# Finer waits in the pool mixer, gating norms inside the gating mixer, earlier weight loads and a second bank for the last norms

**Trace summary.** One profiled execution on the slowest core, in us unless ns is written; L12 is line 12 of the kernel. 1 busy time (PEld: TensorE's weight loads), 2 busy tenths in 40 slices (PEclk: granted clock), 3 DMA queues, 4 the chain that ended last, 5 costly groups with the idle time before them and its releaser, 6 DMA issues.

```text
span 1324.2 us, 23177 instructions; the slowest of 8 cores (1314.7 to 1324.2 us)
## 1 busy us (share of the span) xinstructions
PE 1252.3 (95%) x7520; PEld 672.0 (51%) x7520; DVE 768.6 (58%) x1478; ACT 587.1 (44%) x1092; POOL 144.3 (11%) x168
## 2 busy tenths in 40 slices
PE   2879999999999999998999999899999999999996
PEld 0435555555555555544444555455545555554543
DVE  3476865545444554559688777564545454454576
ACT  3448433333333333365444566533333333333375
POOL 2100000000000000054331331000000000000041
PEclk9989999999999999999999999899999999999998
DMA  9998667526353533311100008511213030200025
GB/s 203 211 214 141 103 82 132 86 44 104 50 94 52 93 63 66 65 33 33 32 1 1 1 1 144 112 32 33 44 22 65 1 64 16 49 1 0 1 79 193
DMA packets 20961, 91.43 MB, mean 69 GB/s; under 512 B 2752, under 2 KB 7152, under 8 KB 12768
## 3 DMA queue, kind: packets, MB, share of 16 engines
q0 software_dynamic: 11664, 76.52, 33.1%
q1 hardware_dynamic: 9184, 13.43, 3.2%
HBM read 145.95 MB, written 11.01 MB: 119 GB/s over the span
## 4 chain that ended last, share of the span: by engine, by line
PE 85%; DMA 5%; DVE 5%; issue 3%; ACT 2%; POOL 1%; DVEq 0%; ACTq 0%; SPq 0%; POOLq 0%
PE ps L427 34%; PE ps L447 34%; PE ps L498 4%; DMA ring<-w_pack 4%; PE ps L484 4%; PE ps L408 3%; PE ps L522 2%; PE ps L347 1%; PE ps L358 1%; DVE hT_sb L1050 1%; DMA arena<-ln_b 1%; DVE xT_sb L1324 1%; DVE xT_sb L1159 1%; POOL sq L1655 1%; PE ps L509 1%
## 5 line engine op out<-in xcount | busy, mean ns | idle before, releaser
L1159 DVE SCALAR_TENSOR_TENSOR xT_sb<-ps,modT,xT_sb 128x512 f32<-128x512 f32 (+3 forms) x688 | 434.8, 638 | 427.1 <-PE ps L447 400.5
L447 PE MATMUL ps<-arena,ring 128*128 128x384 bf16 (+3 forms) x2624 | 524.1, 344 | 11.9 <-ACT arena L831 7.7
L427 PE MATMUL ps<-hT_sb,ring 128*128 128x384 bf16 (+2 forms) x2592 | 527.6, 348 | 4.8 <-DMA ring<-w_pack 2.9
L831 ACT ACTIVATE arena<-ps 128x384 bf16<-128x384 f32 (+3 forms) x324 | 170.7, 528 | 496.5 <-PE ps L427 496.5
L447 PEld LDWEIGHTS ps<-arena,ring 128*128 128x128 bf16 x2624 | 254.0, 98 | 230.3 <-issue 17.3
L427 PEld LDWEIGHTS ps<-hT_sb,ring 128*128 128x128 bf16 x2592 | 252.8, 99 | 225.0 <-issue 11.9
L837 ACT ACTIVATE arena<-arena 128x384 bf16<-128x384 bf16 (+3 forms) x324 | 182.0, 562 | 29.2 <-ACT arena L831 0.7
L780 ACT ACTIVATE sq<-xT_sb 128x384 bf16<-128x384 f32 (+5 forms) x216 | 106.6, 530 | 72.3 <-DVE xT_sb L1159 29.4
L1635 POOL DMA_DIRECT2D ring<-w_pack x62 | 34.2, 554 | 869.9 <-PE ps L358 334.1
L1655 POOL TENSOR_TENSOR sq<-sq 128x384 f32<-128x384 f32 (+3 forms) x70 | 81.1, 1158 | 180.3 <-ACT sq L780 174.1
L484 PE MATMUL ps<-hT_sb,ring 128*128 128x384 bf16 (+1 forms) x320 | 65.1, 350 | 0.1
(11 more groups left out here) (104 smaller groups left out, 578.3 us busy)
## 6 DMA issues: line engine op xcount, KB each, us to landing
ring<-w_pack POOLq DMA_DIRECT2D x62, 1024.0 KB, 10.4
xT_sb<-x_pack POOLq DMA_DIRECT2D x3, 1536.0 KB, 37.7
xT_sb<-x_pack POOLq DMA_DIRECT2D x2, 2048.0 KB, 34.1
y_pack<-xT_sb SPq DMA_DIRECT2D x8, 512.0 KB, 2.9
y_pack<-xT_sb SPq DMA_DIRECT2D x8, 384.0 KB, 2.6
ring<-w_pool POOLq DMA_DIRECT2D x1, 1024.0 KB, 32.1
y_pack<-xT_sb SPq DMA_DIRECT2D x4, 256.0 KB, 3.8
arena<-sp_pack POOLq DMA_DIRECT2D x1, 736.0 KB, 17.4
```

Of the source, the lines that this page charges most:

```text
L427: ins = pe.matmul(p[:, 0:n], pv(key, 512)[:, dc, fc * 128:(fc + 1) * 128], hT[:, dc, c0:c0 + n], start=(dc == 0), stop=(dc == 7))
L447: ins = pe.matmul(p[:, 0:w], pv(key, 1024)[:, fc, dco * 128:(dco + 1) * 128], av[:, fc, a0:a0 + w], start=(fc == 0), stop=(fc == 3))
L831: act.activation(out=av, in_=ps[book.get(("bank", "up", l, b, g, fc), 0)][:, 0:n], func=AF.Relu).then_inc(relu_d.up(l, b, g, fc), 1)
L1159: dve.scalar_tensor_tensor(out=xs, in0=p[:, 0:n], scalar=mcol(l, vG, dco), in1=xs, op0=ALU.mult, op1=ALU.add).then_inc(x_d.up(*name), 1)
```

**Starting point.**

| what | value |
|---|---|
| time, median of 3 runs | 1325.84 us (1324.16 to 1479.43) |
| time of the profiled execution | 1325.81 us |
| span of its slowest core; all cores | 1324.2 us; 1314.7 to 1324.2 us |
| PE (TensorE matmul) busy | 1252.3 us (95%) |
| DVE (VectorE) busy | 768.6 us (58%) |
| ACT (ScalarE) busy | 587.1 us (44%) |
| POOL (GpSimd) busy | 144.3 us (11%) |
| PE in the chain that ended last | 85% |
| L1050, DVE, product with the root (the norms' `z`) | 48 times, 44.3 us, 975 ns each |
| L1655, POOL, sum of squares | 70 times, 81.1 us, 1158 ns each |

**Reference program.**

```python
def pool_mixer(h, buf, pos0, w_pool, pool_scale):
    ...
    for gi, w in enumerate(POOL_WINDOWS):              # 2, 4, 8, 16
        sl = slice(gi * POOL_GROUP, (gi + 1) * POOL_GROUP)
        ...
        means.append((hi[:, :, sl] - lo) / cnt)
    d = (mean - h.astype(jnp.float32)).astype(h.dtype)
    y = jnp.einsum('blgc,gcd->blgd', d, w_pool).reshape(B, L, D)
    ...
def sgu_mixer(h, w_in, b_in, ln_g, ln_b, w_sp, b_sp, w_out):
    z = jax.nn.gelu(h @ w_in + b_in, approximate=False)
    u, v = jnp.split(z, 2, axis=-1)
    v = layer_norm(v, ln_g, ln_b)
    ...
    mixed = jnp.einsum('gts,bnsgc->bntgc', w_eff, vc) + b_sp.T[None, None, :, :, None]
    y = (u * mixed) @ w_out
    ...
def channel_mlp(h, w1, w2):
    a = jax.nn.relu(h @ w1)
    return (a * a) @ w2

def trunk(...):
    for i in range(DEPTH):                             # 2
        sh1, sc1, g1, sh2, sc2, g2 = ada_modulation(c, w_ada[i], b_ada[i])
        h = modulate(x, norm_g[i, 0], sh1, sc1)
        y = pool_mixer(...) if i % 2 == 0 else sgu_mixer(...)
        x = x + g1 * y
        h = modulate(x, norm_g[i, 1], sh2, sc2)
        x = x + g2 * channel_mlp(h, mlp_w1[i], mlp_w2[i])
    return rms_norm(x, final_g), ...
```

**Change tried.** In the pool mixer, the matmuls of a channel group wait for that group's quarter of the norm instead of for all four quarters; VectorE's order is rearranged around it (`xpm`, `z("m1")`, `xpm(4, ...)`, the history's steps). The norms g2, g3 and g4 are taken inside the gating mixer: their squares, roots, products and modulations stand between the mixer's own work. The first two weight pieces of the second MLP are issued by GpSimd before the last group's value tiles instead of behind them. For the last MLP block the rotation has six banks, and the norms f1 and f0 use bank 6 while f4 and f2 keep bank 7.

```diff
 # TensorE
         def next_bank(name, freed, *key):
             b = turn[0]
-            turn[0] = (b + 1) % 7
+            turn[0] = (b + 1) % nturn[0]
...
         def stat(tag):
-            if tag in ("f3", "fr"):
+            if tag in ("f1", "f0"):
+                book[("bank", "st", tag)] = 6
+                p = bank(6, y_d, tag, 3 if tag == "f0" else 7)
+            elif tag in ("f3", "fr"):
...
         def pm(g, dco):
-                pe.wait_ge(z_d.h, z_d.at("p%d" % g, 3))
+            if oc == 0:
+                pe.wait_ge(z_d.h, z_d.at("p%d" % g, gi))
...
-                    if b == 7 and (g, i) in ((2, 3), (4, 0)):
-                        stat("g%d" % (g // 2 - 1))
+                    if b == 7 and (g, i) in ((2, 3), (3, 3)):
+                        stat("g%d" % (g - 2))
...
-            if (kind, i) == (0, 1):
-                stat("g2")
-            if (kind, i) == (0, 5):
-                stat("g3")
         for tt in range(3):
             gv(0, tt, 0)
             gv(0, tt, 1)
+            if tt == 1:
+                stat("g2")
...
-                    if g > 1 and i == 3:
+                    if g > 1 and i == 6:
                         stat("n%d" % (g - 2))
...
-                    if (g, i) == (1, 9):
-                        stat("g4")
             gv(g, nt - 1, 0)
             gv(g, nt - 1, 1)
+            if g < 3:
+                stat("g%d" % (g + 2))
             for d in range(8):
                 ot(g - 1, d)
...
+            if (b, g) == (7, 4):
+                turn[0], nturn[0] = turn[0] % 6, 6
...
 # ScalarE
         for fc in range(8):
             gelu_u(0, fc)
-            if fc == 3:
-                root("g3")
+            sq("g2", fc)
         for tt in range(3):
             gelu_v(0, tt)
+            if tt == 1:
+                root("g2")
         for g in range(1, 5):
             for fc in range(8):
                 gelu_u(g, fc)
-                if g == 1:
-                    sq("g4", fc)
-                if g > 1 and fc == 3:
+                if g > 1 and fc < 2:
+                    sq("n%d" % (g - 2), fc + 6)
+                if g > 2:
+                    aff("n%d" % (g - 3), fc)
+                if g < 3 and fc > 1:
+                    sq("g%d" % (g + 2), *((0, 1), (2, 3), (4,), (5,), (6,), (7,))[fc - 2])
+                if g > 1 and fc == 6:
                     root("n%d" % (g - 2))
...
 # VectorE
-        z("m1", 1, 2, 3)
+        z("m1", 1)
+        xpm(2, 2)
+        z("m1", 2)
+        xpm(2, 3)
+        z("m1", 3)
...
-        xdn(0, 7, 4, 0, 1, 2)
-        z("g2", 0, 1, 2, 3)
-        aff("g2", *range(8))
-        xdn(0, 7, 4, 3, 4, 5)
-        z("g3", 0, 1, 2, 3)
-        xdn(0, 7, 4, 6, 7)
-        aff("g3", *range(8))
+        xdn(0, 7, 4, *range(8))
         vtile(0, 0)
...
         vnorm(0, 2)
+        z("g2", 0, 1, 2, 3)
...
-            xot(g - 1, *range(8))
+            for d in range(8):
+                xot(g - 1, d)
+                if g < 4 and d < 4:
+                    aff("g%d" % (g + 1), 2 * d, 2 * d + 1)
+                if g < 3 and 4 <= d:
+                    z("g%d" % (g + 2), d - 4)
...
 # GpSimd
         for g in range(1, 5):
-            if g == 1:
-                add("g4", *range(1, 8))
+            if g < 3:
+                add("g%d" % (g + 2), *range(1, 8))
+            if g == 4:
+                load(*PIECES[47:49])
             for tt in range(GR[g][1] // 128):
                 lnr(g, tt)
             if g < 4:
                 add("n%d" % (g - 1), *range(1, 8))
-        load(*PIECES[47:])
+        load(*PIECES[49:])
```

More of the change, by code:

```diff
@@ L238, in cols @@
         return GR[int(tag[1])]
-    SUMMED = ("g0", "g1", "g2", "g3", "g4", "n0", "n1", "n2", "f4", "f1")
+    SUMMED = ("g0", "g1", "g2", "g3", "n0", "g4", "n1", "n2", "f4", "f1")
     INBANK = SUMMED + ("f2", "f0", "f3", "fr")
@@ L306, in tensor @@
         held = [None] * 8
-        turn = [0]
+        turn, nturn = [0], [7]
         def bank(b, freed, *key):
@@ L726, in build @@
     TILES = [(g, tt) for g in range(5) for tt in range(GR[g][1] // 128)]
-    VTURN = TILES[:7] + ["smod"] + TILES[7:]
+    VTURN = TILES[:11] + ["smod"] + TILES[11:]
     def vslot(who):
@@ L959, in scalar @@
                 both(0, b, g, fc)
-                if b == 7 and (g, fc) in ((2, 3), (4, 0)):
-                    root("g%d" % (g // 2 - 1))
-                if b == 7 and g and fc:
+                if b == 7 and (g, fc) in ((2, 3), (3, 3)):
+                    root("g%d" % (g - 2))
+                if b == 7 and g in (1, 2) and fc:
                     sq("g%d" % (g - 1), 2 * fc - 2, 2 * fc - 1)
-                if b == 7 and g > 1 and fc == 0:
+                if b == 7 and g in (2, 3) and fc == 0:
                     sq("g%d" % (g - 2), 6, 7)
-        root("g2")
-        sq("g3", 6, 7)
         for fc in range(8):
             gelu_u(0, fc)
-            if fc == 3:
-                root("g3")
+            sq("g2", fc)
         for tt in range(3):
             gelu_v(0, tt)
+            if tt == 1:
+                root("g2")
         for g in range(1, 5):
@@ L983, in scalar @@
                 gelu_v(g, tt)
[L984 to L989, removed]
+            if g < 3:
+                root("g%d" % (g + 2))
+            if g == 4:
+                aff("n2", *range(8))
+            sq("n%d" % (g - 1), *range(8 if g == 4 else 6))
         both(1, 0, 0, *range(4))
@@ L1189, in smod @@
                 if tag == "g4":
-                    dve.wait_ge(vn_d.h, vn_d.at(*TILES[5]))
+                    dve.wait_ge(vn_d.h, vn_d.at(*TILES[9]))
                 if tag == "n4":
@@ L1408, in vector @@
         xpm(2, 1)
-        z("m1", 1, 2, 3)
+        z("m1", 1)
[3 more added lines that the diff above has]
+        z("m1", 3)
         aff("m1", 1, 3)
-        xpm(2, 2)
         ada_all(0, 7)
-        xpm(2, 3)
         aff("m0", 5, 7)
@@ L1433, in vector @@
         psum(4, 2)
+        xpm(4, 0)
         xdn(0, 0, 0, 0, 1, 2)
@@ L1438, in vector @@
         xdn(0, 0, 0, 4, 5)
-        xpm(4, 0)
         dve.wait_ge(zl_d.h, zl_d.at("z"))
         dve.tensor_tensor(out=zl, in0=zl, in1=bcast(modT[:, 0, 1, 0, 0:1], [NSEQ, 8], [0, 16]), op=ALU.mult).then_inc(zl_d.up("a"), 1)
-        xdn(0, 0, 0, 6)
+        xdn(0, 0, 0, 6, 7)
         z("m3", 0, 1, 2, 3)
+        xpm(4, 1, 2)
         aff("m3", 1, 3, 5, 7)
-        xpm(4, 1)
-        xdn(0, 0, 0, 7)
-        xpm(4, *range(2, 8))
+        xpm(4, *range(3, 8))
         xdn(0, 0, 1, 0, 1, 2, 3)
@@ L1462, in vector @@
         xdn(0, 0, 3, 4)
+        xdn(0, 0, 3, 5)
         hist("c")
-        xdn(0, 0, 3, 5)
+        xdn(0, 0, 3, 6)
         hist(2)
-        xdn(0, 0, 3, 6)
+        xdn(0, 0, 3, 7)
+        xdn(0, 0, 4, 0)
         hist(4)
-        xdn(0, 0, 3, 7)
+        xdn(0, 0, 4, 1)
         hist(8)
@@ L1471, in vector @@
         for gi in range(4):
-            xdn(0, 0, 4, gi)
+            xdn(0, 0, 4, gi + 2)
             histd(gi)
-        xdn(0, 0, 4, 4, 5, 6)
+        xdn(0, 0, 4, 6)
         spx()
@@ L1538, in vector @@
                         mixu(g - 1, i - 1)
-                    if g > 1 and 3 <= i < 7:
-                        z("n%d" % (g - 2), i - 3)
+                    if g > 1 and i in (4, 5, 6):
+                        z("n%d" % (g - 2), *((0,), (1, 2), (3,))[i - 4])
                 elif i >= 8:
@@ L1548, in vector @@
             vnorm(g, nt - 1)
-            if g == 1:
-                z("g4", 0, 1, 2, 3)
-                smod(1, 0, 0)
-            xot(g - 1, *range(8))
[L1553 to L1556, removed]
+            for d in range(8):
[4 more added lines that the diff above has]
+                    z("g%d" % (g + 2), d - 4)
+                if g == 2 and d == 7:
+                    smod(1, 0, 0)
+                    smod(1, 0, 1)
+                    smod(1, 0, 2)
         for cc in range(8):
@@ L1686, in gpsimd @@
         add("g1", *range(1, 8))
+        load(("out", 1, 0))
         add("g2", *range(1, 7))
-        load(("out", 1, 0))
+        load(("out", 1, 1))
         add("g2", 7)
-        add("g3", *range(1, 8))
-        load(("out", 1, 1))
         for tt in range(3):
```

**Estimate beforehand.** TensorE was taken to set the time, busy for 95% of the span; only its idle time and slow clock could be won back. 4 + 5 + 7 + 1.5 = 17.5 us gave 1308 us, range 1299 to 1318 us.

**Outcome.** Faster: a run takes 1.4% less time than it did.

The changed kernel takes 0.9862 of the time before, with a 95% interval of 0.9817 to 0.9907: faster, by about 18.3 us of 1326. The profiled execution took 1307.59 us, against 1325.81 us before. Some executions had the cores of a die at a lower clock than the rest and are left out of all comparisons here; of the changed kernel 1307.59 and 1308.54 us remain.

What follows compares the result with a forecast made beforehand.

Steps and rivals of the forecast that it cites:

- a finer wait in the pool mixer: Pool mixer: waits per channel group win back most of TensorE's 4.55 us pause for a norm's last quarter; counted 4 us.
- the gating norms: Gating mixer's entry and g4 sum: 3.1 us idle at clock 0.83 and 1.6 us more; counted 5 us.
- where the second MLP begins: Second MLP's start: TensorE waits 2.9 us for weights and 6.2 us for a relu, clock 0.66; counted 7 us.
- at the end: At 1290 to 1300 us, 1.3 us idle; of it and its neighbours a second bank gives 1.5 us.
- VectorE has the same work to do behind it, so I count 4 us: Pool mixer: most of the 4.55 us pause goes, but VectorE's work behind it limits the gain to 4 us.
- wait of 1.86 us for a bank: Pool mixer: TensorE stands still for 1.86 us, later than the 4.55 us pause, until a bank is free.
- empty that queue earlier: Second MLP's start: two weight pieces issued ahead empty the DMA queue earlier; part of the 7 us counted there.
- later pieces that still collide with these rows: Second MLP's start: two later pieces still collide with the second half of the layer norm's rows; the count stays 7 us.
- a wait for norm g4's sum: At 690 to 700 us the g4 sum costs another 1.6 us; part of the 5 us counted for the gating mixer.
- the strongest way to a slower kernel: VectorE falls behind in the mixer and six banks stall: about 25 us new waits, 1339 us; slower by over 2%: 0.02.
- stalls by six banks: Last block: six banks stall it; together with VectorE falling behind in the mixer, new waits of about 25 us.

**Why the prediction was right in its time and wrong in three of its four terms.**

The kernel became faster by 1.4% (ratio 0.9862, 0.9817 to 0.9907), as forecast, and the profiled execution's 1307.59 us is the forecast time of 1308 us almost to the digit. That is luck. The forecast had put 17.5 us together from four terms: 4 us for a finer wait in the pool mixer, 5 us for the gating norms, 7 us where the second MLP begins (a wait for weights and one for a late relu) and 1.5 us at the end. Measured on the slowest cores, stretch by stretch, they are 12.1 us, 1.3 us (7.3 us won at the entry to the gating mixer, 6.0 us lost inside it), 3.6 us (3.7 us at the weights, nothing at the relu) and 1.3 us. One term was 8.1 us too small, two were 3.7 and 3.4 us too large, and they cancel.

**The main cause is the pool mixer.** With its part of the change (the finer wait, and the order on VectorE around it) taken back out, and all else left in, the kernel was only 0.32% faster than before (0.9968, 0.9954 to 0.9982): 4.2 of 18.3 us remained. With the finer wait alone put into the kernel before, the stretch from the sum of norm m0 (the first token group's norm before the first MLP) to the sample tokens' pool matmuls fell from 120.9 to 111.1 us; with the new order of VectorE as well it is 108.8 us.

**The step that failed: "VectorE has the same work to do behind it, so I count 4 us".** TensorE's wait for the last quarter of a norm, 4.55 us, was read rightly. But VectorE's work could have eaten up the gain only if VectorE had been busy all along, and it was not. These are its own rows right after TensorE's pause in the kernel before (start, us, instruction, idle time before it and what ended it):

```profile
79.33 0.75 DVE L1122 SCALAR_TENSOR_TENSOR xT_sb<-ps,modT,xT_sb 128x512 f32<-128x512 f32 x1 [2.12 <-PE ps L408]
...
84.95 1.23 DVE L1050 TENSOR_TENSOR hT_sb<-xT_sb,rstd 128x1024 bf16<-128x1024 f32 x1 [3.61 <-ACT rstd L803]
```

VectorE finished the norm at about 77.2 us, then stood 2.12 us for the matmuls that had been waiting for it, and 3.61 us for the root of norm m1, whose sum TensorE could only take behind those matmuls. TensorE and VectorE waited for each other in turn, so that the pause lay on the longest chain at full price. In the changed kernel both of VectorE's waits are gone, and it goes on at 77.07 us with the same operations.

**The clock made the price higher than the wait.** In the kernel before, the eight matmuls behind the pause took 3.57 us at a granted clock of 0.50, which is the lower of TensorE's two clocks (1.2 against 2.4 GHz), and norm m1's sum 2.56 us; after the change, with 0.59 us of pause, both take 1.89 us at 1.00. The pause cost 3.96 + 1.68 + 0.67 = 6.3 us, not 4.55 us. The Trainium skill (TensorE: Matmul & The Clock Gate, "Part 1: The HAM clock gate") says that an idle TensorE is taken down to half its clock; the trace agrees, with 3.57 us against 1.89 us for the same eight matmuls. I had added the clock in the other stretches, but not here. The other 5.8 us of the stretch are mostly waits that the forecast left out and that are gone, 1.62 us for the next norm and 0.56 and 1.61 us for banks, and 16 matmuls right ahead of the sample tokens' pool matmuls, which took 4.25 us and now take 2.76 us. The waits around these are about as long as before (0.84 and 1.04 us, where they were 0.92, 0.80 and 0.23 us); with the finer wait alone the waits stayed as they were and the matmuls took 2.76 us on six of eight cores. So these 1.5 us are the clock's, and what set it there is not shown. The wait of 1.86 us for a bank, which the forecast had named, shrank to 0.31 us, but a wait for ScalarE behind it grew from 1.36 to 2.76 us.

**The second step that failed: two weight pieces ahead "empty that queue earlier", so that the late relu comes earlier.** The chain was read rightly: the relu stands behind ScalarE's squares, these behind VectorE, and VectorE behind the layer norm's gains. The cure was not. The second half of the gains and shifts has no place in SBUF until the first half is used, so it is asked for only then, when the two early pieces have long been loaded. The changed kernel's rows on the SyncE queue for the first and the second half, the time from issue to landing of these two loads (the shortest is the first half's), and VectorE's use of the second half with ScalarE's square that waits behind it:

```profile
781.37 0.33 SPq L1737 DMA_DIRECT2D arena<-ln_g  x1
...
811.54 0.33 SPq L1737 DMA_DIRECT2D arena<-ln_g  x1
```

```profile
DMA to landing us min/median/max: 3.7/6.8/10.0
```

```profile
821.67 1.29 DVE L1340 TENSOR_TENSOR arena<-arena 128x512 f32<-128x512 f32 x2 [7.11 <-DMA arena<-ln_g]
...
826.28 0.52 ACT L785 ACTIVATE sq<-xT_sb 128x384 bf16<-128x384 f32 x1 [9.53 <-DVE xT_sb L1142]
```

The second half is asked for at 811.54 us and used at 821.67 us, 10.1 us later; in the kernel before these were 828.58 and 839.21 us, 10.6 us. The wait for the relu stayed at 6.0 us (6.2 us before). Issuing the two pieces late again brought back a wait for weights of 3.8 us and left the relu's wait at 5.8 us, at 1311.22 us in one execution; so the early loads are worth the wait for weights and the slow matmuls behind it, 3.7 us on the slowest core, and nothing at the relu.

That weights filling the DMA make these rows late, as the forecast had it, is not refuted by this. The forecast had itself named later pieces that still collide with these rows, and the change left them where they were. In both kernels a later piece of 1 MB is issued some 1.75 us ahead of the second half (at 809.79 us in the changed kernel), and this half lands after 10.0 us (8.2 to 12.7 us on the eight cores), while the first half, with no weight piece issued right ahead of it, landed after 3.7 us (3.3 to 4.8 us). No run took that piece away, so this stays an argument from two loads. What was tested is the other end of the chain: moving VectorE's use of those gains behind its last two residual blocks took the relu's wait away altogether: 1298.78 us in one execution, and 26.4 us on every core from n3's sum to n4's (the norms of the second MLP's last two token groups), where the changed kernel needs 31.5 to 35.5 us. That shows the chain, and that it can be cut by the order on VectorE.

**The third: the gating norms' sum had no term for VectorE falling behind.** The forecast counted 5 us for taking a norm's work away from the mixer's entry and from a wait for norm g4's sum. The entry gave more: all idle time there is gone, and the first value tile ends 7.3 us earlier than the pool mixer alone explains. The wait for g4's sum (1.64 us) went too. But the mixer itself takes 6.0 us longer than before, and 1.3 us are left. What came in are waits for VectorE, the same four on all eight cores (start, us, instruction, idle time before it), from the changed kernel's PE timeline:

```profile
696.16 1.89 PE L502 MATMUL ps<-ring,hT_sb 128*128 128x512 bf16 x8 [1.10 <-DVE arena L1318]
723.14 2.76 PE L488 MATMUL ps<-hT_sb,ring 128*128 128x384 bf16 x16 [1.56 <-DVE arena L1318]
737.88 1.89 PE L502 MATMUL ps<-ring,hT_sb 128*128 128x512 bf16 x8 [1.80 <-DVE arena L1318]
777.25 1.89 PE L502 MATMUL ps<-ring,hT_sb 128*128 128x512 bf16 x8 [1.59 <-DVE arena L1318]
```

They add up to 6.05 us. This is the mechanism that the forecast had named as the strongest way to a slower kernel, VectorE falling behind in the mixer; it happened, at a quarter of the 25 us given for it and six banks together, and the other half of that story, stalls by six banks, is not seen: at the end TensorE waits 3.1 us in all, against 4.4 us before. With the sums of norms n1 and n2 three u blocks earlier the last three of these waits vanished, but 3.3 us of waits for GpSimd's sums replaced them; so the place of the sum is part of the cause, and how much VectorE's added work is by itself stays open.

**The end** was sized rightly: 1.3 us measured, 1.5 us forecast. No run took the gating norms or the second bank out alone, so these two terms are read from the stretches and their rows.

**What to carry to other kernels.**

Before you discount a wait that you win back because the next engine has the same work to do, look at that engine's own idle time right behind the wait: if it waits in turn for the engine that you set free, the two wait for each other and the whole pause is on the chain, together with the slow matmuls that follow it. A load that is late because its buffer comes free late isn't helped by moving other loads that are done long before it is asked for; see which loads are issued right beside it, or move what stands behind its use. And when a sum of terms comes out right, compare it stretch by stretch between marks that both traces have: here three terms were wrong by 8, 4 and 3 us under a total that was right within 1 us.

**What the runs showed of the hardware.**

- A switch of ScalarE between the mixer's GELU and the functions of the root took 1.28 us, and the next instruction began 0.01 us behind it. The changed kernel's ScalarE timeline around a root in the mixer (start, us, instruction):

```profile
727.19 1.28 ACT L804 ACT_TABLE_LOAD   x1
728.48 0.66 ACT L804 ACTIVATE ps<-ps,epsd 128x512 f32<-128x512 f32 x1
729.24 0.58 ACT L808 ACTIVATE ps<-ps 128x512 f32<-128x512 f32 x1
729.84 1.28 ACT L854 ACT_TABLE_LOAD   x1
```

  A root there thus costs 2.56 us of loads beside 1.2 us of work. The Trainium skill (ScalarE: Activation LUTs, "What ACT_TABLE_LOAD costs") gives about 1283 ns for the load and 1380 ns more for a drain; the trace agrees on the load and shows no drain.
- Pauses of like length were not followed by like clocks. With the finer wait alone, a pause of 2.06 us was followed by 16 matmuls of 384 columns in 4.29 us (granted clock 0.63 in that stretch); with the gains used later, a pause of 2.06 us at the same place was followed by the same matmuls in 2.76 us (1.00), and a slower sum (2.54 us against 1.89 us) only behind them. In the changed kernel a pause of 2.76 us there was followed by 5.28 us for the 16 (0.50).
- A load of 256 KB (a row of the layer norm's gains, spread over 128 partitions) landed 3.7 us after its issue where the DMA share was 0.41 until then, and 10.0 us after it where a weight piece of 1 MB had been issued 1.75 us ahead and the share was 0.87; 3.3 to 4.8 us and 8.2 to 12.7 us on the eight cores.
